# A two-layer encoder on one core: the order of the first loads, with the work that reads them

### What does this kernel compute?

```python
D_MODEL, SEQ, DEPTH, MEM_LEN = 1024, 256, 2, 256

def rms_norm(x, g):
    xf = x.astype(jnp.float32)
    y = xf * lax.rsqrt(jnp.mean(xf * xf, axis=-1, keepdims=True) + NORM_EPS)
    return (y * g.astype(jnp.float32)).astype(x.dtype)
...
def hybrid_mixer(h, w_in, ...):
    (c_q, c_kv, k_rope, g_q, g_k, g_v, d_q, d_k, d_v, gate_pre) = split_cols(h @ w_in, IN_SPLITS)
...
def reference(x, mem, ...):
    for layer in range(DEPTH):
        h = rms_norm(x, mix_pre_g[layer])
        y = hybrid_mixer(h, w_in[layer], ...)
        x = x + rms_norm(y, mix_post_g[layer])

        h = rms_norm(x, mem_pre_g[layer])
        m = rms_norm(mem, mem_norm_g[layer])
        y = memory_cross_attention(h, m, mem_wq[layer], mem_wkv[layer], mem_wo[layer])
        x = x + rms_norm(y, mem_post_g[layer])

        h = rms_norm(x, ffn_pre_g[layer])
        if layer % 2 == 0:
            y = swiglu(h, dense_w_gate[i], dense_w_up[i], dense_w_down[i])
        else:
            y = moe_swiglu(h, moe_w_router[i], moe_b_router[i], ...)
        x = x + rms_norm(y, ffn_post_g[layer])
    return x
```

### What was edited?

SyncE issues the rotary table, the iota table and the router weights and bias after the third raw tile; ScalarE issued them at its start. GpSimd waits for the first raw tile before it issues the second norm weights and the memory rows, and issues the nine small norm weights after its first reciprocal root. GpSimd's wait for the tables stands ahead of the grouped-query rows. ScalarE makes the router's high part after the squares of the memory rows, and its two exponentials for lambda after unit 9 of 12; VectorE makes the router's low part and the gained memory rows after unit 5, and the lambda products behind them, before unit 6.

```diff
--- before.py
+++ after.py
@@ -302,6 +302,11 @@
                              (2 * w, nk - 2, w, chunks(W, k0 + 2, nk - 2, c0, w))]
                     put(n[0], parts)
                     n[0] += 1
+                    if n[0] == 3:
+                        sp.dma_start(rope[:, :, :], A["rope"].rearrange("(t p) c -> p t c", p=P)).then_inc(s_const, 16)
+                        sp.dma_start(iota[:, :], A["consts"][1]).then_inc(s_const, 16)
+                        sp.dma_start(wr[:, :, :], A["moe_w_router"][0].rearrange("(k p) e -> p k e", p=P)).then_inc(s_const, 16)
+                        sp.dma_start(brt[:, :], A["moe_b_router"][0].partition_broadcast(P)).then_inc(s_const, 16)
 
             def gate_up(Wg, Wu, row0, col, tile0, it):
                 for h in range(2):
@@ -499,15 +504,17 @@
                 ins.then_inc(s_subsq, 1)
 
             step(nc.gpsimd.memset(mhalf[:, :], -0.5))
+            pool.wait_ge(s_raw[0], 32)
             load_gain(1)
-            load_small(0)
             mem_rows()
-            pool.wait_ge(s_const, 64)
             for L in range(DEPTH):
                 norm(N_MIX, 0.5)
+                if L == 0:
+                    load_small(0)
                 norm(N_MEM)
                 rsqrt((N_LAT, N_LAT + 2, Q_LORA), (N_LAT + 2, N_LAT + 4, KV_LORA))
                 pool.wait_ge(s_acc, T_MEM[L])
+                pool.wait_ge(s_const, 64)
                 gqa_rows(L)
                 pool.wait_ge(s_rows, 5 * L + 4)
                 pool.wait_ge(s_spill, 64 * (L + 1))
@@ -533,10 +540,6 @@
         @blk.scalar
         def _(act):
             act.dma_start(ident[:, :], A["consts"][0]).then_inc(s_ident, 16)
-            act.dma_start(rope[:, :, :], A["rope"].rearrange("(t p) c -> p t c", p=P)).then_inc(s_const, 16)
-            act.dma_start(iota[:, :], A["consts"][1]).then_inc(s_const, 16)
-            act.dma_start(wr[:, :, :], A["moe_w_router"][0].rearrange("(k p) e -> p k e", p=P)).then_inc(s_const, 16)
-            act.dma_start(brt[:, :], A["moe_b_router"][0].partition_broadcast(P)).then_inc(s_const, 16)
             c = Counts()
 
             def advance(limit):
@@ -746,17 +749,16 @@
                     x_squares(N_MIX)
                 if L == 0:
                     advance(4)
-                if L == 0:
-                    act.wait_ge(s_const, 64)
-                    nc.scalar.activation(wr_split[:, :, 0:NE], wr[:, :, :], ACT.Copy).then_inc(s_wr, 1)
                 w_in = linear(3, 4)
                 run(w_in, 2)
                 act.wait_ge(s_mem, 16 * (L + 1))
                 squares([(S1[:, t, :], N_MEM + t) for t in range(NT)], lambda t: None)
-                run(w_in, 2)
+                if L == 0:
+                    act.wait_ge(s_const, 64)
+                    nc.scalar.activation(wr_split[:, :, 0:NE], wr[:, :, :], ACT.Copy).then_inc(s_wr, 1)
+                run(w_in, 7)
                 act.wait_ge(s_lamq, L + 1)
                 nc.scalar.activation(lam[:, 2:4], lam[:, 0:2], ACT.Exp).then_inc(s_lame, 1)
-                run(w_in, 5)
                 act.wait_ge(s_acc_free, c.acc)
                 squares([(Z[:, t, 0:Q_LORA], N_LAT + t) for t in range(NT)] +
                         [(Z[:, t, Q_LORA:C_ROPE], N_LAT + 2 + t) for t in range(NT)], lambda i: None)
@@ -1183,21 +1185,20 @@
                     residual(S1, N_POST, s_res)
                 advance(c.done + 4)
                 w_in = linear(3, 4, lambda b, t: Z[:, t, W1C * b:W1C * b + W1C], W1C, N_MIX, 2.0)
-                run(w_in, 2)
+                run(w_in, 5)
+                if L == 0:
+                    dve.wait_ge(s_wr, 1)
+                    V.tensor_tensor(wr_split[:, :, NE:2 * NE], wr[:, :, :], wr_split[:, :, 0:NE].bitcast(f32),
+                                    ALU.subtract).then_inc(s_wrl, 1)
+
+                dve.wait_ge(s_ssq, c.norm + 1)
+                pre_gain(S1, S1)
 
                 dve.wait_ge(s_sg, 16 * 9 * (L + 1))
                 lq = sg[:, SG_LAM:SG_LAM + 128].rearrange("p (m a d) -> p m a d", m=2, a=2)
                 lp = scratch[:, 0:64].rearrange("p (m d) -> p m d", m=2)
                 link(V.tensor_tensor(lp, lq[:, :, 0, :], lq[:, :, 1, :], ALU.mult))
                 V.tensor_reduce(lam[:, 0:2], lp, AX, ALU.add).then_inc(s_lamq, 1)
-                run(w_in, 3)
-                if L == 0:
-                    dve.wait_ge(s_wr, 1)
-                    V.tensor_tensor(wr_split[:, :, NE:2 * NE], wr[:, :, :], wr_split[:, :, 0:NE].bitcast(f32),
-                                    ALU.subtract).then_inc(s_wrl, 1)
-
-                dve.wait_ge(s_ssq, c.norm + 1)
-                pre_gain(S1, S1)
                 run(w_in, 3)
 
                 own_rows()
```

More of the change, by code:

```diff
@@ L1200, in _ @@
                 pre_gain(S1, S1)
+                dve.wait_ge(s_sg, 16 * 9 * (L + 1))
+                lq = sg[:, SG_LAM:SG_LAM + 128].rearrange("p (m a d) -> p m a d", m=2, a=2)
+                lp = scratch[:, 0:64].rearrange("p (m d) -> p m d", m=2)
+                link(V.tensor_tensor(lp, lq[:, :, 0, :], lq[:, :, 1, :], ALU.mult))
+                V.tensor_reduce(lam[:, 0:2], lp, AX, ALU.add).then_inc(s_lamq, 1)
                 run(w_in, 3)
```

### What did one profiled run look like?

One profiled execution on the slowest core, in us unless ns is written; L12 is line 12 of the kernel. 1 busy time (PEld: TensorE's weight loads), 2 busy tenths in 40 slices (PEclk: granted clock), 3 DMA queues, 4 the chain that ended last, 5 costly groups with the idle time before them and its releaser, 6 DMA issues.

```text
span 2031.2 us, 26738 instructions
## 1 busy us (share of the span) xinstructions
PE 1879.3 (93%) x8702; PEld 1513.9 (75%) x8702; DVE 1379.7 (68%) x1748; ACT 1112.8 (55%) x1636; POOL 153.8 (8%) x183
## 2 busy tenths in 40 slices
PE   5899998887999789999978869999999999999997
PEld 4687776776788677777767667877777777777775
DVE  4644555555455656455556458888888888888887
ACT  3444454343444444544434347777777777777775
POOL 2070003011000104300111010000000000000000
PEclk8999999988999989999988969999999999999999
DMA  8444424333555354434244229999999999999994
GB/s 287 157 135 136 159 90 134 125 125 101 189 187 186 124 192 145 146 124 146 82 147 156 73 76 357 326 357 325 355 327 354 327 354 328 355 327 355 328 354 163
DMA packets 302167, 442.26 MB, mean 218 GB/s; under 512 B 15216, under 2 KB 226032, under 8 KB 302096
## 3 DMA queue, kind: packets, MB, share of 16 engines
q1 hardware_dynamic: 294960, 422.63, 61.5%
q0 software_dynamic: 5392, 18.42, 3.1%
q10 hardware_dynamic: 1744, 0.27, 0.1%
HBM read 436.02 MB, written 5.24 MB: 217 GB/s over the span
## 4 chain that ended last, share of the span: by engine, by line
PE 87%; DVE 6%; ACT 3%; POOL 2%; DMA 1%; issue 1%; DVEq 0%; SPq 0%; ACTq 0%; POOLq 0%
PE ps L1482 26%; PE ps L1484 24%; PE ps L1483 24%; PE ps L1582 3%; PE ps L1602 3%; PE ps L1591 2%; PE ps L1829 2%; PE ps L1626 1%; DMA raw<-in_w_in_dram 1%; DVE w_lo L273 1%; PE ps L1549 1%; ACT w_hi L268 1%; PE ps L1840 1%; DVE E L1120 1%; PE ps L1562 1%
## 5 line engine op out<-in xcount | busy, mean ns | idle before, releaser
L273 DVE TENSOR_TENSOR w_lo<-raw,w_hi 128x1024 fp32r<-128x1024 f32 (+2 forms) x806 | 953.0, 1222 | 263.9 <-ACT w_hi L268 255.4
L268 ACT ACTIVATE w_hi<-raw 128x1024 fp32r<-128x1024 f32 (+2 forms) x806 | 806.9, 1047 | 299.0 <-PE ps L1484 287.9
L1482 PE MATMUL ps<-w_hi,oT_hi 128*128 128x512 f32 (+1 forms) x968 | 400.4, 414 | 20.5 <-DVE oT_lo L905 6.3
L1484 PE MATMUL ps<-w_hi,oT_lo 128*128 128x512 f32 (+1 forms) x968 | 384.2, 397 | 0.0
L1483 PE MATMUL ps<-w_lo,oT_hi 128*128 128x512 f32 (+1 forms) x968 | 382.8, 395 | 0.0
L1482 PE MATMUL ps<-w_hi,hT_hi 128*128 128x512 f32 (+1 forms) x752 | 305.4, 406 | 34.8 <-DVE w_lo L273 12.6
L1484 PE MATMUL ps<-w_hi,hT_lo 128*128 128x512 f32 (+1 forms) x752 | 299.6, 398 | 0.0
L1483 PE MATMUL ps<-w_lo,hT_hi 128*128 128x512 f32 (+1 forms) x752 | 299.4, 398 | 0.0
L1482 PEld LDWEIGHTS ps<-w_hi,oT_hi 128*128 128x128 f32 x968 | 185.6, 192 | 75.4 <-DVE w_lo L273 10.7
L1484 PEld LDWEIGHTS ps<-w_hi,oT_lo 128*128 128x128 f32 x968 | 185.4, 191 | 41.7
L1483 PEld LDWEIGHTS ps<-w_lo,oT_hi 128*128 128x128 f32 x968 | 186.4, 193 | 33.4
(11 more groups left out here) (209 smaller groups left out, 1641.5 us busy)
## 6 DMA issues: line engine op xcount, KB each, us to landing
raw<-in_moe_w_gate_dram SPq DMA_DIRECT2D x176, 512.0 KB, 4.9
raw<-in_moe_w_up_dram SPq DMA_DIRECT2D x176, 512.0 KB, 6.2
raw<-in_moe_w_down_dram SPq DMA_DIRECT2D x176, 512.0 KB, 4.7
raw<-in_w_in_dram SPq DMA_DIRECT2D x72, 512.0 KB, 4.6
raw<-in_mem_wkv_dram SPq DMA_DIRECT2D x32, 512.0 KB, 5.1
raw<-in_w_branch_dram SPq DMA_DIRECT2D x24, 512.0 KB, 4.6
raw<-in_w_in_dram SPq DMA_DIRECT2D x24, 480.0 KB, 6.9
raw<-in_dense_w_gate_dram SPq DMA_DIRECT2D x22, 512.0 KB, 4.0
```

What stands on the lines that cost most here:

```text
L268: nc.scalar.activation(w_hi[:, hi_slot(us), 0:w], raw_of(us), ACT.Copy).then_inc(s_hi, 1)
L273: nc.vector.tensor_tensor(w_lo[:, hi_slot(us), 0:w], raw_of(us), w_hi[:, hi_slot(us), 0:w].bitcast(f32), ALU.subtract).then_inc(s_lo, 1)
L1482: T.matmul(out, a_hi, b_hi, start=start, stop=False)
L1484: return T.matmul(out, a_lo, b_hi, start=False, stop=stop)
```

### How fast was the old version?

| what | value |
|---|---|
| time, median of 3 runs | 2029.61 us (2020.08 to 2029.85) |
| the profiled execution, its span | 2031.2 us |
| PE busy | 1879.3 us (93%) |
| DVE busy | 1379.7 us (68%) |
| ACT busy | 1112.8 us (55%) |
| POOL busy | 153.8 us (8%) |
| mean granted TensorE clock | 0.963 of full speed |
| first 60 us: moved, mean rate | 17.19 MB, 287 GB/s |

### Did it help?

Run time stayed within half a per cent, down by 0.44%.

| | before | after |
|---|---|---|
| time, median of 16 runs each | 2029.45 us (2013.68 to 2032.87) | 2019.51 us (2006.73 to 2022.16) |
| ratio | | 0.9956, 95% interval 0.9939 to 0.9973 |
| span of the profiled execution | 2031.2 us | 2015.6 us |
| mean granted clock in it | 0.963 | 0.967 |
| first projection matmul | 25.25 us | 15.69 us |

The kernel became 0.44% faster by the ratio, 8.9 us (0.27% to 0.61%, or 5.5 to 12.4 us, by the interval); the medians differ by 9.9 us.

A forecast was written before the change was run, and what follows sets the result against it. The start was bound by the first weight tile, then by the token chain; the rest by matmuls. First matmul 10.8 us earlier, 1 us of clock against 1 us of stall: 2029.6 - 10.8 = about 2018.5 us, range 2010 to 2026.

The forecast's parts named there:

- the token chain: At the kernel's start, gain row to split tokens: becomes the limit at 12.8 us, plus about 1.5 us for a low split.
- The slow stretch of the transfers: Between 12 and 14 us, full engines move only 96 GB/s against 409 later: small-row traffic of tables and broadcasts.
- The first norm weights: Mix gain row, 1.5 MB with the tokens, lands near 6.5 us; first matmul near 14.4 us, 10.8 us earlier.
- The first tile: First weight tile, 2.6 MB in all by then, lands near 9 us and is no longer last.
- The clock: First matmuls ran at 0.40 us against 0.22; a shorter idle stretch returns at most 2.5 us, 1 us added.
- The fourth tile: It now stands behind the tables; 1 us of stall is charged.
- The forecast of the cover: Six units of 12 matmuls at 0.22 us cover the fourth tile until about 30 us.
- the strongest way to slower: Tables, memory rows and gain rows delay the fourth tile; ScalarE stalls matmuls over 12 us: 2031 us; slower had chance 0.05.
- The rest shifts as a whole: The rest of the kernel is paced by the matmuls and moves with the earlier start: 2029.6 less 10.8 us.
- The better chance (0.54): Whole kernel: chance 0.54 of faster, against 0.41 for within 0.5% and 0.05 for slower.

### Why was the prediction right, and where a step of it was off?

The prediction was a time of 2018.5 us (2010 to 2026) from 2029.6 us; measured were 2019.51 us and a ratio of 0.9956. The mechanism it named holds: the first projection matmul waited for the first raw weight tile, and once the other loads stand behind that tile, the token chain is what is waited for. **The main cause of the gain is the earlier landing of the first weight tile: the first projection matmul starts at 15.69 us instead of 25.25 us, 9.6 us earlier, where the medians differ by 9.9 us and the ratio gives 5.5 to 12.4 us. With all loads put back to the start, and only the new order of their readers kept, the first matmul fell back to 25.07 us and the ratio to 0.9992 (0.9974 to 1.0010).**

Step by step:

- *The slow stretch of the transfers (10 to 16 us in the kernel before, engines full at some 100 GB/s) was put down to the small rows of tables and broadcasts alike.* This step was wrong in its share, though the sum did not need it. The tables alone, put back to the start, delayed the first matmul by 0.6 us and made no slow stretch; on top of all of GpSimd's loads they cost 2.8 us (22.28 against 25.07 us). The nine small norm weights that GpSimd broadcasts to 128 partitions are the costly part: with everything else early and only these nine late, the first matmul came at 17.99 us, 7.1 us earlier than with all of them early. In that kernel the nine were issued from 13.90 us on, and the slow stretch followed them, at 20 to 26 us. A view of the kernel before points to it, the share of each queue in the transfer engines' time over the first 60 us (kind, packets, MB, share of 16 engines; q0 is GpSimd's queue, q10 ScalarE's with identity and tables, q1 SyncE's):

```profile
q1 hardware_dynamic: 6930, 13.79, 63.9%
q0 software_dynamic: 1040, 3.11, 22.2%
q10 hardware_dynamic: 1744, 0.27, 2.8%
```

  22.2% of 60 us are 13.3 us for 3.11 MB, where SyncE's queue took 63.9%, 38.3 us, for 13.79 MB and so would have needed 8.6 us. The 1744 packets of identity and tables took only 1.7 us. Those 13.3 us hold all of GpSimd's loads; the same view of the slow stretch alone, 10 to 16 us, shows who held the engines there:

```profile
q0 software_dynamic: 191, 0.19, 76.2%
q1 hardware_dynamic: 187, 0.34, 20.8%
q10 hardware_dynamic: 192, 0.03, 2.9%
```

  GpSimd's queue took 76.2% of the engines' time for 0.19 MB, the tables 2.9% for as many packets. Packets counted without their time misled.

- *The first norm weights were to land at 6.5 us and the first matmul to start at 14.4 us.* Measured: 7.81 us and 15.69 us. The span from norm weights to first matmul was right (6.25 + 1.5 = 7.8 us forecast, 7.88 us measured). The landing was mis-sized by 1.3 us, and not by the rate: by 6.5 us the engines had moved 234 GB/s x 6.5 us = 1.52 MB, about the 1.57 MB that tokens and norm weights make. But 0.07 MB of that was the identity, which the forecast had not counted, and some of it the first weight tile, issued 0.5 us behind the norm weights. When VectorE could start at 7.81 us, 1.88 MB had been moved, 0.24 MB more than tokens, norm weights and identity. Either bytes issued later went ahead of some issued earlier, or the landing showed some time after its last byte; the trace does not separate the two. Both ways a landing is later than the bytes issued up to it divided by the rate.

- *The first tile was to land by 9 us, no longer last.* No longer last is right: ScalarE went from its last token copy at 12.86 us straight on to the weights. GpSimd, which waits for that tile, went on at 11.30 us, so the landing was up to 2.3 us later than forecast and still about 2 us ahead of need.

- *The clock was to give back 1 us of at most 2.5, by a shorter idle stretch of PE.* The size was about right, the reason was not borne out. The granted clock was again 0.54 between 16 and 18 us; 8 matmuls came 0.40 us apart (the half clock) instead of 14, which against the 0.217 us of the later ones makes 1.6 us lost instead of 2.9, so 1.3 us came back. PE had been idle for 2.9 us instead of 10.7 us. But with only the tables put back it was idle for 2.9 us too and 12 matmuls came 0.40 us apart, and with all of GpSimd's loads put back it was idle for 8.35 us and only 5 did. The length of the idle stretch does not order these runs, and that about 1 us came back was luck. The Trainium skill, "TensorE: Matmul & The Clock Gate", Part 1, says that an idle engine is put down to 1.2 GHz and gets 2.4 GHz back once it has been busy for a while; the rows agree, 0.40 us a matmul early on and 0.22 us after.

- *The fourth tile, behind the tables, was charged 1 us of stall.* There was none: its low part was ready at 32.24 us, and PE worked on earlier units until 32.97 us. Only 0.7 us was left: the same slow stretch, now at 22 to 27 us, had ScalarE waiting 4.07 us for this tile. The forecast of the cover, six units of 12 matmuls at 0.22 us and so until about 30 us, left out the half clock and had the start 1.3 us too early; measured against a cover to 30 us, a tile ready at 32.24 us would have been late. This is also why the strongest way to slower, a stall of over 12 us there, did not come. The risk was real in kind: with memory rows and norm weights issued early and the rest late, the slow stretch caught the third tile and the matmuls lost 0.7 us.

- *The rest shifts as a whole.* It does: 10.8 us at the end of the input projection, 9.9 us between the medians. (The sum as written, 2029.6 less 10.8, is 2018.8 us and not 2018.5; that changes nothing.) In its parts the first matmul came 9.6 us earlier, not 10.8 us. From there to the end of the input projection the changed kernel takes 35.28 us against 36.54 us, 1.3 us less, all of it by the clock, where the forecast had 1 us of clock against 1 us of stall. A start forecast 1.3 us too early was cancelled by the stall that did not come and by 0.3 us more from the clock, and that the forecast 10.8 us was met to a tenth at this point was luck. The better chance (0.54) was put on faster, by more than 0.5%; the measured 0.44% lies just within 0.5%, and its interval reaches to both sides of 0.5%.

How the loads get in each other's way: the Trainium skill, "DMA: Bandwidth & Descriptors", section "Issuing engines are not separate DMA queues", says that transfers issued by ScalarE, SyncE and GpSimd end up on the same 16 engines and interleave. The runs agree: nine loads from GpSimd's queue moved the landing of the first norm weights, on SyncE's queue, from 7.81 to 10.50 us. The same page's "Rules for kernel authors" would merge many small transfers into one, as those under 64 KB are mostly overhead. For GpSimd's nine, seven of them of 16 or 32 KB, the runs bear out that they cost far more than their 480 KB; merging them was not tried. For the tables on ScalarE's queue, 4 to 104 KB each, they show a delay of only 0.6 us by themselves, and of 2.8 us on top of GpSimd's loads.

What stays open: whether the nine loads are slow for their small rows, for reading one row 128 times, or for being issued through GpSimd's queue. The broadcast of a full norm vector on that queue, 128 rows of 4 KB, made no slow stretch; small rows on ScalarE's queue made none either. The combination did, and no run took it apart. Why the tables cost 2.8 us on top of GpSimd's loads, with 2.9% of the engines' time in the slow stretch, is open too. And the times resolve differences of 1 to 3 us poorly: with the nine small loads back at the start the first matmul came 3.0 us later, yet the ratio was 0.9950, no worse than the changed kernel's 0.9956.

### What carries over to other kernels?

Find the first transfer that the first large piece of work needs and let only what that work reads stand ahead of it, on every queue and not just on the one it uses. Rank the loads in its way by the time their queue takes from the transfer engines, not by bytes or by packets: here 480 KB of small broadcasts cost 3 us by themselves and 7 us on top of the other loads, and 1.5 MB of long rows about 1 us by themselves. Loads that each cost little alone can cost much together, here 0.6, 1.2 and 3.0 us alone and 9.4 us together, so their prices are not added. Then check that the first work covers the place to which the slow loads have moved; here 0.7 us was to spare, and with another order of the same loads 0.7 us was lost.

### What did the runs show of the hardware?

- Nine small broadcasts on GpSimd's queue (480 KB, 128 rows each) are followed by 6 to 8 us in which the transfer engines are nearly full and move about 80 to 160 GB/s instead of some 400. This stretch began 6 to 10 us after the first of the nine was issued, in all eight profiles, wherever they were issued: at 2.0 us it lay at 10 to 16 us, at 13.9 us at 20 to 26 us, at 15.7 us at 26 to 32 us.
- In the kernel before, between 10 and 16 us, GpSimd's queue had 191 packets of 1 KB on average and 76.2% of the time of 16 engines, an estimate of 0.38 us of an engine for each. SyncE's 187 packets of 1.8 KB took 0.11 us each by the same sum. With the memory rows early, GpSimd's 319 packets of 3.9 KB between 3 and 11 us (41.2%) took 0.17 us each.
- The 1744 packets of identity and tables on ScalarE's queue took 2.8% of the transfer engines' time in the first 60 us, 1.7 us; issued early, the tables delayed the first matmul by 0.6 us by themselves and by 2.8 us on top of GpSimd's loads.
- The half clock after an idle stretch varied from kernel to kernel without following its length: after 2.9 to 3.2 us of idle PE 8, 8, 11, 11 and 12 matmuls came 0.40 us apart, after 8.35 us 5, after 10.5 to 10.7 us 11 and 14.
- Two executions of nearly the same work differed by 3 us in one short stretch, where the granted clock differed too (0.83 against 1.00 between 70 and 90 us). A landmark ahead of such a stretch tells a change of 10 us in a kernel of 2 ms better than the whole span does.
